# Expert-choice top-k on two half rows per expert, with the first weight splits moved behind it

### Which function is being tuned?

```python
SEQ, D_MODEL, N_EXPERTS, D_FF = 1024, 1024, 16, 2816
def _expert_choice_moe(h, w_router, w_gate, w_up, w_down):
    b, s, d = h.shape
    capacity = EC_CAPACITY_FACTOR * s // N_EXPERTS          # 2 * 1024 // 16 = 128
    affinity = jax.nn.softmax((h @ w_router).astype(jnp.float32), axis=-1)
    gate, idx = lax.top_k(jnp.swapaxes(affinity, 1, 2), capacity)
    xg = jax.vmap(lambda hb, ib: hb[ib])(h, idx)
    act = jax.nn.silu(jnp.einsum('becd,edf->becf', xg, w_gate)) * jnp.einsum('becd,edf->becf', xg, w_up)
    y = jnp.einsum('becf,efd->becd', act, w_down) * gate[..., None].astype(h.dtype)
    return jax.vmap(lambda ib, yb: jnp.zeros((s, d), yb.dtype).at[ib.reshape(-1)].add(yb.reshape(-1, d)))(idx, y)
```

### What does the change do?

Each expert's row of 1024 affinities is laid as two rows of 512: tokens 0 to 511 on partitions 0 to 15, tokens 512 to 1023 on partitions 32 to 47. The 16 rounds run on 48 partitions by 512 columns and give two sorted lists of 128 per expert. The second list is copied backwards, both are turned by TensorE, and element i of the first is compared with element 127 - i of the second; the larger of each pair is kept, so that the 128 kept are the best of 1024 (in another order). The mixer clears the 48 rows with a memset on VectorE. The three first splits (`split_low`) and the maximum that gives the weights stand behind the copy of `token_next`, which starts the gather.

```diff
--- before.py
+++ after.py
@@ -328,6 +328,7 @@
         shifted = sem("shifted")
         exped = sem("exped")
         softmaxed = sem("softmaxed")
+        affinity_cleared = sem("affinity_cleared")
         dve_chain = sem("dve_chain")
         act_chain = sem("act_chain")
 
@@ -823,12 +824,13 @@
                 for g, (_, end) in enumerate(MID_GROUPS):
                     if end == t + 1:
                         root_mid(g)
+            act.wait_ge(affinity_cleared, 1)
             act.wait_ge(shifted, 1)
             nc.scalar.activation(logit[:], logit[:], ACT.Exp).then_inc(exped, 1)
             for b in range(2):
                 u = ("T", 0, b)
                 wait_work(act, u)
-                nc.scalar.activation(affinity[:, HALF * b:HALF * (b + 1)], work_bank(u)[0:EXPERTS, :], ACT.Copy)
+                nc.scalar.activation(affinity[32 * b:32 * b + EXPERTS, :], work_bank(u)[0:EXPERTS, :], ACT.Copy)
 
         @block.vector
         def _(dve):
@@ -1267,6 +1269,8 @@
                 take_mid(1, i)
             for _ in range(2):
                 split_low()
+            wait_work(dve, ("Z", HD - 1, 3))
+            nc.vector.memset(affinity, 0.0).then_inc(affinity_cleared, 1)
             dve.wait_ge(row_in, 16)
             for t in range(NT):
                 take_mid(2, t)
@@ -1649,10 +1653,13 @@
         act_sb = sb("act", [P, D])
         actT = [[sb(f"actT{s}{k}", [P, KC, P], F32R) for k in range(2)] for s in range(2)]
         y_sb = sb("y", [P, D])
-        left = [silu[0:EXPERTS, :], act_sb[0:EXPERTS, :]]
-        top = sb("top", [EXPERTS, CAPACITY])
-        top_at = sb("top_at", [EXPERTS, CAPACITY], U32)
-        top_at_f = sb("top_at_f", [EXPERTS, CAPACITY])
+        ROWS, SECOND = 32 + EXPERTS, 32
+        left = [silu[0:ROWS, 0:SEQ // 2], act_sb[0:ROWS, 0:SEQ // 2]]
+        top = sb("top", [ROWS, CAPACITY])
+        top_at = sb("top_at", [ROWS, CAPACITY], U32)
+        pair = sb("pair", [ROWS, 2, CAPACITY])
+        first_wins = sb("first_wins", [P, EXPERTS], U32)
+        token_f = sb("token_f", [P, EXPERTS])
         weight = sb("weight", [P, EXPERTS])
         token = sb("token", [P, EXPERTS], U32)
         weight_now = sb("weight_now", [P, 1])
@@ -1840,9 +1847,6 @@
                 nc.vector.tensor_tensor(xgT[1][:, 4 * u:4 * u + 4, :], turn[u][:], xgT[0][:, 4 * u:4 * u + 4, :],
                                         ALU.subtract).then_inc(x_split, 1)
 
-            for k in range(AHEAD):
-                split_low(0, k)
-
             now = affinity
             for r in range(ROUNDS):
                 eight = slice(8 * r, 8 * r + 8)
@@ -1852,13 +1856,23 @@
                     chain.link(nc.vector.match_replace(left[r % 2], top[:, eight], now[:], -1.0))
                     now = left[r % 2]
             chain.wait()
-            nc.vector.tensor_copy(top_at_f[:], top_at[:]).then_inc(chosen, 1)
+
+            for of, lists in enumerate((top, top_at)):
+                nc.vector.tensor_copy(pair[0:SECOND, of, :], lists[0:SECOND, :])
+                ins = nc.vector.tensor_copy(pair[SECOND:ROWS, of, :], lists[SECOND:ROWS, ::-1])
+            ins.then_inc(chosen, 1)
             dve.wait_ge(lists_turned, 1)
-            chain.link(nc.vector.tensor_copy(weight[:], turn[0][:, 0, 0:EXPERTS]))
-            ins = nc.vector.tensor_copy(token[:], turn[0][:, 1, 0:EXPERTS])
-            ins.then_inc(lists_taken, 1)
+            high, low = turn[0][:, 0, 0:EXPERTS], turn[0][:, 0, SECOND:ROWS]
+            chain.mark(nc.vector.tensor_scalar(token_f[:], turn[0][:, 1, SECOND:ROWS], float(SEQ // 2), None, ALU.add))
+            chain.link(nc.vector.tensor_copy(weight[:], low))
+            chain.link(nc.vector.tensor_tensor(first_wins[:], high, weight[:], ALU.is_ge))
+            chain.link(nc.vector.copy_predicated(token_f[:], first_wins[:], turn[0][:, 1, 0:EXPERTS]))
+            nc.vector.tensor_copy(token[:], token_f[:]).then_inc(lists_taken, 1)
             dve.wait_ge(lists_taken, 1)
             nc.vector.tensor_copy(token_next[:], token[:, 0:1]).then_inc(indices_next, 1)
+            nc.vector.tensor_tensor(weight[:], weight[:], high, ALU.max).then_inc(lists_taken, 1)
+            for k in range(AHEAD):
+                split_low(0, k)
             for u in range(2):
                 x_part(0, u)
 
@@ -1904,9 +1918,9 @@
             pe.sem_inc(unit_done, PARTS)
 
             pe.wait_ge(chosen, 1)
-            nc.tensor.transpose(turn[0][:, 0, 0:EXPERTS], top[:], ident[0:EXPERTS, 0:EXPERTS])
-            nc.tensor.transpose(turn[0][:, 1, 0:EXPERTS], top_at_f[:], ident[0:EXPERTS, 0:EXPERTS]
-                                ).then_inc(lists_turned, 1)
+            for of in range(2):
+                last = nc.tensor.transpose(turn[0][:, of, 0:ROWS], pair[:, of, :], ident[0:ROWS, 0:ROWS])
+            last.then_inc(lists_turned, 1)
 
             def turn_x(e):
 
@@ -1917,7 +1931,7 @@
                         last = nc.tensor.transpose(turn[u][:, c, :], xg[:, kc * P:(kc + 1) * P], ident)
                     last.then_inc(x_turned, 1)
 
-            pe.wait_ge(lists_taken, 1)
+            pe.wait_ge(lists_taken, 2)
             turn_x(0)
 
             def turn_act(e, i):
@@ -2048,7 +2062,7 @@
     with ExitStack() as sems, nc.sbuf_tensor("cst", [P, N_CONST], F32) as cst, \
             nc.sbuf_tensor("store", [P, SEQ], F32) as store:
         x_in = [sems.enter_context(nc.semaphore(f"x_in{t}")) for t in range(NT)]
-        affinity = store[0:EXPERTS, :]
+        affinity = store[0:32 + EXPERTS, 0:SEQ // 2]
         stored = mixer(nc, sems, x_in, x, consts, norm_mix, w_in, (decay_fwd, decay_bwd), ret_norm, positions,
                        (gate_w_fwd, gate_w_bwd), (gate_b_fwd, gate_b_bwd), gla_norm, (w_branch_ret, w_branch_gla),
                        w_out, norm_ffn, w_router, cst, store, affinity, sums, x_mid, h_mid)
```

### What did one profiled run look like?

How to read it: one execution, slowest core, us unless ns; L and a number is a source line. 1 busy time by engine, 2 the same in 40 slices (tenths; PEclk the granted TensorE clock), 3 DMA queues, 4 the chain that set the end, 5 groups by cost and what they waited for, 6 DMA issues and landing times. The chain is left out here.

```text
span 2867.6 us, 36835 instructions
## 1 busy us (share of the span) xinstructions
PE 2718.8 (95%) x13534; PEld 2322.0 (81%) x13534; DVE 1936.5 (68%) x1934; ACT 1613.2 (56%) x1475; POOL 215.3 (8%) x232
## 2 busy tenths in 40 slices
PE   7999999999999999925999999999999999999994
PEld 6888887888888888824888888888888888888883
DVE  6523425354454234367898889888889889888985
ACT  6233334343442322313777877787787777777774
POOL 0011010100101101000000000000000000000000
PEclk9999999999999999966999999999999999999997
DMA  3124252422535434253999999999999999999994
GB/s 118 46 97 78 62 91 52 81 74 59 96 60 132 88 96 149 101 227 126 368 377 383 388 372 385 384 385 374 382 379 389 376 382 372 390 382 375 382 375 183
DMA packets 253667, 689.30 MB, mean 240 GB/s; under 512 B 18416, under 2 KB 75888, under 8 KB 253584
## 3 DMA queue, kind: packets, MB, share of 16 engines
q1 hardware_dynamic: 228736, 624.63, 58.4%
q0 software_dynamic: 24848, 63.52, 10.4%
HBM read 633.57 MB, written 54.53 MB: 240 GB/s over the span
## 5 line engine op out<-in xcount | busy, mean ns | idle before, releaser
L1835 DVE TENSOR_TENSOR e_part<-e_raw,e_part 128x2048 fp32r<-128x2048 f32 (+2 forms) x576 | 1196.7, 2110 | 192.7 <-ACT e_part L1785 191.4
L1785 ACT ACTIVATE e_part<-e_raw 128x2048 fp32r<-128x2048 f32 (+2 forms) x576 | 1009.2, 1773 | 314.6 <-PE e_y_ps L1957 171.1
L105 PE MATMUL m_proj<-m_hT,m_w_part 128*128 128x512 f32 (+1 forms) x2352 | 557.7, 395 | 4.9 <-DVE m_hT L862 3.1
L105 PEld LDWEIGHTS m_proj<-m_hT,m_w_part 128*128 128x128 f32 (+1 forms) x2352 | 436.9, 187 | 107.4 <-issue 9.0
L1977 PE MATMUL e_gate_ps<-e_part,e_xgT 128*128 128x512 f32 (+1 forms) x2304 | 496.9, 373 | 1.5 <-DVE e_xgT L1840 1.5
L1957 PE MATMUL e_y_ps<-e_part,e_actT 128*128 128x512 f32 x2112 | 497.6, 392 | 0.0
L1977 PE MATMUL e_up_ps<-e_part,e_xgT 128*128 128x512 f32 (+1 forms) x2304 | 489.0, 371 | 0.0
L1977 PEld LDWEIGHTS e_gate_ps<-e_part,e_xgT 128*128 128x128 f32 x2304 | 423.1, 189 | 62.9 <-issue 1.9
L1977 PEld LDWEIGHTS e_up_ps<-e_part,e_xgT 128*128 128x128 f32 x2304 | 421.6, 188 | 59.9
L1957 PEld LDWEIGHTS e_y_ps<-e_part,e_actT 128*128 128x128 f32 x2112 | 392.7, 188 | 79.3
L842 DVE TENSOR_TENSOR m_w_part<-m_w_raw,m_w_part 128x1024 fp32r<-128x1024 f32 (+1 forms) x93 | 112.1, 1211 | 146.1 <-ACT m_w_part L516 146.1
(11 more groups left out here) (241 smaller groups left out, 1856.5 us busy)
## 6 DMA issues: line engine op xcount, KB each, us to landing
e_raw<-in_w_down_dram SPq DMA_DIRECT2D x160, 1024.0 KB, 7.4
e_raw<-in_w_gate_dram SPq DMA_DIRECT2D x128, 1024.0 KB, 8.0
e_raw<-in_w_up_dram SPq DMA_DIRECT2D x128, 1024.0 KB, 8.6
e_raw<-in_w_gate_dram SPq DMA_DIRECT2D x64, 768.0 KB, 8.8
e_raw<-in_w_up_dram SPq DMA_DIRECT2D x64, 768.0 KB, 6.0
m_w_raw<-in_w_in_dram SPq DMA_DIRECT2D x64, 512.0 KB, 4.7
ret_sum<-m_stage POOLq DMA_DIRECT2D x64, 256.0 KB, 4.8
gla_sum<-m_stage POOLq DMA_DIRECT2D x64, 256.0 KB, 4.8
```

The lines of the kernel that those rows point to most:

```text
L105: last = nc.tensor.matmul(out, x_at(x[xi], kc), w_at(w[wi], kc), start=start and kc == 0 and (xi, wi) == (0, 0), stop=stop and kc == chunk ...
L1785: nc.scalar.activation(part[k % PARTS][0][:, 0:size(k)], raw[k % RAW][:, 0:size(k)], ACT.Copy).then_inc(w_high, 1)
L1835: nc.vector.tensor_tensor(part[k % PARTS][1][:, 0:size(k)], raw[k % RAW][:, 0:size(k)], part[k % PARTS][0][:, 0:size(k)], ALU.subtract).th ...
```

### What were the times without the change?

| what | value |
|---|---|
| device time, median of 3 (lowest to highest) | 2869.19 us (2868.93 to 2869.42) |
| the profiled execution: its time / its span | 2869.58 us / 2867.6 us |
| PE busy | 2718.8 us (95%) |
| DVE busy | 1936.5 us (68%) |
| ACT busy | 1613.2 us (56%) |
| POOL busy | 215.3 us (8%) |
| DMA moved | 689.30 MB, mean 240 GB/s |

### Did it help?

Faster: a run takes 1.2% less time than it did.

The changed kernel takes 2835.46 us (median of 4 runs, 2833.61 to 2837.19) against 2869.31 us before (4 runs): a ratio of 0.9879, with a 95% interval of 0.9862 to 0.9897, so 34 us or 1.2% faster. The profiled execution took 2835.1 us, its span is 2833.0 us.

What follows compares the result with a forecast made beforehand. VectorE alone was taken to bound the kernel between mixer and expert loop. Gains of 14.9 + 24.9 less 1.4, 0.3 and 0.5 make 37.6 us, which gives 2831.6 us; range 2828 to 2838 us.

Steps and rivals of the forecast that it cites:

- The halves: In the 16 rounds: 47 row scans each save 0.53 us with 512 columns instead of 1024, 24.9 us gained.
- The move: Between mixer and rounds: without the three splits ahead, rounds start at about 1244.5 instead of 1259.37 us, 14.9 us gained.
- The join: Behind the rounds: three more list copies at about 0.25 us and three small operations at about 0.21 cost 1.4 us.
- The step that failed in size: At gather and mixer: the gather may meet the first weight refills, the memset may delay the mixer, 0.5 us together.
- the 0.3 us: During the gather: three splits and the maximum make 7.2 us against VectorE's 6.96 us of idleness, so 0.3 stick out.
- The strongest way to the other side: In the expert loop: falling out of step loses 2.8% of 1487 us, 42 us, giving 2874 us; called unlikely.

Runs made afterwards that it cites:

- the move alone: The kernel before, whole rows kept, with only the three first weight splits moved behind the copy that starts the gather: 2858.53 us, ratio 0.9961.

### Why was the prediction right, and where its terms were off?

Main cause: VectorE alone held up the kernel between the mixer and the loop over experts, and the change shortens its work there by 40.3 us, 24.9 in the 16 rounds of top-8 and 15.4 by starting them earlier, of which 6.6 us are given back around them: 1.72 at the end of the mixer, 1.23 in the join of the two half lists and 3.65 in the gather of the tokens. The kernel went from 2869.31 to 2835.46 us; 2831.6 with a range of 2828 to 2838 was forecast. In the two traces the gain is 34.6 us where 37.6 were forecast: gather and mixer cost 4.6 us more than was allowed for them, and the other stretches gave 1.6 more. Of these, 1.20 us come from TensorE's clock at the start of the loop, which no term of the forecast covers; without them the time would still lie in the range.

The halves: right to a tenth. The step was that a scan costs by columns like VectorE's split, at any number of partitions: 47 scans times 0.53 us, 24.9 us. The rounds went from 58.87 to 33.94 us, 24.93 less. With the halves alone, the three first weight splits back ahead of the rounds, the kernel took 2847.54 us and its rounds the same 33.94.

The move: right in its mechanism. The step was that without the splits ahead of them the rounds would start at about 1244.5 us instead of 1259.37. They started at 1245.72, only 0.38 us behind the affinities, but the affinities themselves came 1.72 us later. With the move alone the kernel took 2858.53 us. The two parts are nearly independent: their gains by themselves, 21.8 and 10.8 us against the 2869.34 us of the kernel before that was measured beside them, add up to 32.6, the change has 33.9.

The join (copies, two transpositions and a compare that make one list of two): forecast to cost 1.4 us, measured 1.23 (2.51 us from the last round to the list instead of 1.28).

The step that failed in size: "The gather may meet the first refills of weights, and the memset may delay the mixer: 0.5 us together", and with it the 0.3 us by which the splits were to stick out of VectorE's idle time during the gather. Instead of 0.8 us the gather alone costs 3.65: TensorE's first transposition of the gathered tokens comes 8.85 us behind the list (the end of the copy that hands GpSimd the tokens of expert 0) instead of 5.20. The splits themselves fitted in, done 3.92 us before VectorE had tokens to split. The forecast named the refills but sized them without a row behind the number, and of the splits it asked only whether they fit, not what they do to the gather. They do two things.

First, the running split shuts out GpSimd's issue of the gather: the issue takes 2.31 us instead of 1.02. In five kernels with splits right behind the list it ended 0.88 to 0.90 us behind the end of the first split (its start plus 2.29 us), whether it lasted 2.23, 2.31 or 3.01 us; when ScalarE made a pause of 1.91 us before the splits, it took 1.02 us. The Trainium skill, "SBUF — State Buffer", section "SBUF: two separate sides", says that GpSimd and VectorE share a pair of ports as an exclusive lock, and that a VectorE operation with two SBUF inputs, as a split is, blocks a GpSimd operation that reads SBUF; the trace agrees that the issue waits the split out, and that the ports are the reason no run here shows.

Second, each finished split frees a raw buffer, and its refill is in the way of the tokens: from the end of the issue to the first transposition there were 5.68 us; with the refills held until the tokens were there, 3.44, and 3.33 in the kernel before. With the refills held the kernel took 2833.45 us, with the pause 2832.56; both lie so near the 2835.46 us of the changed kernel that the traces and not the times carry these two points.

A term that was missing: the memset itself cost nothing that the traces show (485 ns at 1176.9 us, long before the end of the mixer), but ScalarE's wait for it did. It was put directly ahead of the exp, and the exp table load of 1.28 us, which the kernel before made while it waited for the logits, now came behind the logits: 1.67 us instead of 0.33 from the start of the subtraction to exp, 1.34 us on the path. With that wait put further ahead the load was early again and the 0.33 us were back, at 2833.84 us in all. The Trainium skill, "ScalarE: Activation LUTs", section "What ACT_TABLE_LOAD costs", gives about 1283 ns for the load and 1380 ns more for a drain; the load agrees, but of the drain the path shows nothing, since exp starts 1.30 us after the start of the load.

The remaining 0.38 us of the later affinities come from TensorE's clock. The last eight matmuls of the router took 1.89 us in the changed kernel's trace and 1.06 before: in the window of 1236 to 1238 us the mean granted clock was 0.68, and 0.50 (1.2 GHz) in the 2 us behind it, while before it was still 1.00 (2.4 GHz) in the first of these windows and 0.67 in the second; ahead of the eight TensorE had been multiplying and then waited 0.69 us, in both. In the six further kernels the same eight took 1.06 to 1.89 us, with and without the halves, so their length moves from trace to trace and is not shown to be the change's. Up to them the changed kernel was 0.45 us ahead.

The strongest way to the other side was that the loop, started with nine units of weights loaded instead of twelve, would lose 2.8%, 42 us. It lost nothing: 1401.5 us from its first to its last copy of the output in both traces. The forecast's reason, that the refills resume ahead of the first product, holds in the trace (1284.63 and 1294.45 us); no run withholds them longer to show how much it matters.

### What carries over to other kernels?

The row scans of this kernel cost by their columns, 1.04 ns each, with no price to be seen for more partitions: cut such a row into pieces on idle partitions and join the pieces with few small operations (1.23 us here, for 24.9 gained). Before filling an engine's idle time, look at what it idles for: here work on VectorE held up a gather that GpSimd issued at that moment (1.29 us), and the buffers that this work freed started transfers in the gather's way (2.35 us). Put a wait that is long fulfilled well ahead of the operation that needs it; directly in front of an activation it put the table load on the path here (1.34 us).

### What did the runs show of the hardware?

- MAX8, FIND_INDEX8 and MATCH_REPLACE8 lost 0.53 us each from 1024 columns on 16 partitions to 512 on 48 (1216, 1206 and 1197 ns to 686, 677 and 668): about 1.04 ns a column and some 0.15 us besides.
- A 2.29 us split on VectorE held the gather's issue on GpSimd until 0.88 to 0.90 us behind its end; the issue with no split running took 1.02 us.
- An increment of a semaphore behind an indirect DMA in GpSimd's program was seen by VectorE before the trace has the DMA's instruction begin: the split that waited for it started at 1281.77 us, the instruction at 1281.95. It did not tell that the issue was over.
- The 96.49 to 97.69 us from the loop's first product to its first copy of the output follow TensorE's granted clock in the 5th to 8th us of that stretch (1.00 to 0.74), in kernels with the same instructions there.
